# Two fused transformer blocks on one core: v rows of the gathered experts also in the empty weight ring, more weight spreads, own sum banks for tile 1, later reads

## The diff under test

- `SPILL`: from expert 62 on, v rows may also land in the weight ring, four to a slot: in slots 0 and 1 up to expert 168 and in slot 2 up to 246. `rotate` chooses the buffer that has rested longest. The ring's loads for the second block wait until the last such row has been summed.
- From expert 76 on there are 16 diagonals instead of 8.
- The sum of tile 1 goes to banks 6 and 7; the products of the second block's first tile move to banks 2 and 3, and the read of the sum of tile 0 from expert 1 to 14 of tile 1.
- TensorE's products of the second block and ScalarE's reads of them move to later experts, with 6 experts between product and read.
- VectorE's pieces: the routing step has 23 pieces instead of 22, of which the last three come at 27 to 29 of each 32 experts; the first tile's input, the tables and the additions move to other experts. Each dot product also waits for the diagonal of 16 experts before.

```diff
...
+SPILL = {2: (62, 246), 1: (62, 168), 0: (62, 168)}
...
-SUM_BANK = 2
...
+SPILL_LAST = {2: ("turn", ("ada", 11, 0)), 1: ("group", ("wqb", 7)), 0: ("group", ("wq", 11))}
+ND, MORE_DIAG = 8, 76
...
-META_AT, META_READ = 33, 36
-H0_AT, H0_READ = (37, 40), (40, 43)
-U0_AT = {47: 0, 50: 1, 53: 2, 56: 3}
-Q20_AT = {62: 0, 65: 1, 68: 2, 71: 3}
-COLUMN_LAG = 3
-LN0_AT = {96: 0, 98: 1, 100: 2, 102: 3}
+READ_LAG = 6
+META_AT = 43
+H0_AT = (50, 51)
+U0_AT = {58: 0, 62: 1, 66: 2, 70: 3}
+Q20_AT = {76: 0, 80: 1, 84: 2, 88: 3}
+LN0_AT = {84: 0, 88: 1, 92: 2, 96: 3}
...
-    NARROW.update({("u0", _i): (6, 7), ("q20", _i): (6, 7), ("k20", _i): (0, 1)})
+    NARROW.update({("u0", _i): (2, 3), ("q20", _i): (2, 3), ("k20", _i): (0, 1)})
...
+def rotate(first, more):
+
+
+    at, before, turn = [], [], []
+    last, uses = {}, {}
+    for e in range(TT * EXPERTS):
+        places = first + [k for lo, hi, ks in more if lo <= e < hi for k in ks]
+        k = min(places, key=lambda k: (last.get(k, -1), k))
+        at.append(k)
+        before.append(last.get(k))
+        turn.append(uses.get(k, 0))
+        last[k], uses[k] = e, uses.get(k, 0) + 1
+    return at, before, turn
+
+
+V_AT, V_BEFORE, V_TURN = rotate(list(range(NV)), [(lo, hi, range(NV + 4 * r, NV + 4 * r + 4))
+                                                  for r, (lo, hi) in sorted(SPILL.items())])
+SPILL_DONE = {r: 1 + max(e for e in range(TT * EXPERTS) if (V_AT[e] - NV) // 4 == r) for r in SPILL}
+D_AT, D_BEFORE, _ = rotate(list(range(ND)), [(MORE_DIAG, TT * EXPERTS, range(ND, 2 * ND))])
+
+
+def sum_bank(e):
+
+    return 2 if e < EXPERTS else 6
+
+
...
-        u_rows, v_rows = rows[:, 0:NU, :], rows[:, NU:NU + NV, :]
+        u_rows = rows[:, 0:NU, :]
+
+        def v_row(e):
+
+            k = V_AT[e]
+            if k < NV:
+                return rows[:, NU + k, :]
+            return ring[:, (k - NV) // 4, D * ((k - NV) % 4):D * ((k - NV) % 4 + 1)]
...
-        diag = modr[:, 0:D].rearrange("p (s n) -> p s n", s=8)
+        diag = [modr[:, P * i:P * (i + 1)] for i in range(ND)]
+        diag += [vec[:, 2 * D + P * i:2 * D + P * (i + 1)] for i in range(ND)]
...
-        v_full = [sem(f"v_full{i}") for i in range(NV)]
+        v_full = [sem(f"v_full{i}") for i in range(NV + 4 * RING)]
...
-                if c == LAST_ADA + 3:
+                if c == LAST_ADA + 1:
...
+                if c in (LAST_ADA + 1, LAST_ADA + 2):
+                    sp.wait_ge(flag("expert_summed"), SPILL_DONE[SLOT[c]])
+                if c == LAST_ADA + 3:
...
-                r, k, slot = e // ROUTE, e % ROUTE, e % NV
-                if e >= NV:
-                    pool.wait_ge(flag("expert_summed"), e - NV + 1)
+                r, k, slot = e // ROUTE, e % ROUTE, V_AT[e]
+                if V_BEFORE[e] is not None:
+                    pool.wait_ge(flag("expert_summed"), V_BEFORE[e] + 1)
+                elif slot >= NV:
+                    kind, last = SPILL_LAST[(slot - NV) // 4]
+                    if kind == "turn":
+                        turn_wait(pool, *last)
+                    else:
+                        group_wait(pool, *last)
...
-                    v_rows[:, slot, :], None, T["peer_v"],
+                    v_row(e), None, T["peer_v"],
...
-                slot = e % NV
-                pe.wait_ge(v_full[slot], 16 * (e // NV + 1))
+                pe.wait_ge(v_full[V_AT[e]], 16 * (V_TURN[e] + 1))
...
-                    mm = pe.matmul(psum[:, SUM_BANK + half, :], diag[:, e % 8, :],
-                                   v_rows[:, slot, 512 * half:512 * (half + 1)],
+                    mm = pe.matmul(psum[:, sum_bank(e) + half, :], diag[D_AT[e]],
+                                   v_row(e)[:, 512 * half:512 * (half + 1)],
...
-            pe.wait_ge(flag("sum_read"), 1)
...
+                    pe.wait_ge(flag("sum_read"), 1)
...
-                if e >= 8:
-                    act.wait_ge(flag("expert_summed"), e - 7)
-                act.activation(diag[:, e % 8, :], ident[:, :], ACT.Copy,
+                if D_BEFORE[e] is not None:
+                    act.wait_ge(flag("expert_summed"), D_BEFORE[e] + 1)
+                elif D_AT[e] >= ND:
+                    group_wait(act, "ada", 11)
+                act.activation(diag[D_AT[e]], ident[:, :], ACT.Copy,
...
-                if e - 1 in LN0_AT:
-                    i = LN0_AT[e - 1]
+                if e - READ_LAG in LN0_AT:
+                    i = LN0_AT[e - READ_LAG]
...
-                if e == 70:
+                if e == 92:
+                    read_wait(act, "ada", 11)
...
-                if e == 26:
+                if e == 29:
...
-                if e == META_READ:
+                if e == META_AT + READ_LAG:
...
-                if e in H0_READ:
-                    to_features("h0", 0, META, parts=(H0_READ.index(e),))
-                if e - COLUMN_LAG in U0_AT:
-                    read_columns("u", 0, U0_AT[e - COLUMN_LAG])
-                if e - COLUMN_LAG in Q20_AT:
-                    read_columns("q2", 0, Q20_AT[e - COLUMN_LAG])
+                if e - READ_LAG in H0_AT:
+                    to_features("h0", 0, META, parts=(H0_AT.index(e - READ_LAG),))
+                if e - READ_LAG in U0_AT:
+                    read_columns("u", 0, U0_AT[e - READ_LAG])
+                if e - READ_LAG in Q20_AT:
+                    read_columns("q2", 0, Q20_AT[e - READ_LAG])
...
-                if e == 76:
+                if e == 68:
...
-                if e == 94:
+                if e == 88:
...
+                elif i == 20:
...
-                elif i == 20:
-                    dve.reciprocal(rsm[:, 2 + h0:2 + h1], rsm[:, 2 + h0:2 + h1])
...
+                    dve.reciprocal(rsm[:, 2 + h0:2 + h1], rsm[:, 2 + h0:2 + h1])
+                elif i == 22:
...
-            ROUTE_PIECES, FIRST_NEXT = 22, 6
+            ROUTE_PIECES, FIRST_NEXT = 23, 6
+            PIECE_AT = {k: k for k in range(20)}
+            PIECE_AT.update({27: 20, 28: 21, 29: 22})
...
+                if e >= TOPK:
+                    dve.wait_ge(flag("diag_full"), e - TOPK + 1)
...
-                if e < ROUTE_PIECES // 2:
-                    route_piece(1, 2 * e)
-                    dve.drain()
-                    route_piece(1, 2 * e + 1)
+                if e < (ROUTE_PIECES + 1) // 2:
+                    for i in range(2 * e, min(2 * e + 2, ROUTE_PIECES)):
+                        dve.drain()
+                        route_piece(1, i)
...
-                if r and r + 1 < STEPS and k < ROUTE_PIECES:
-                    route_piece(r + 2, k)
+                if r and r + 1 < STEPS and k in PIECE_AT:
+                    route_piece(r + 2, PIECE_AT[k])
...
-                    last = tt(peer_out[:, sl], psum[:, SUM_BANK + half, :], gate2[:, sl], ALU.mult)
+                    last = tt(peer_out[:, sl], psum[:, sum_bank(EXPERTS * t) + half, :], gate2[:, sl],
+                              ALU.mult)
...
-                if e - 10 in ADA_AT:
-                    add_mod(ADA_AT[e - 10])
+                if e - 24 in ADA_AT:
+                    add_mod(ADA_AT[e - 24])
...
-                if e == 1:
+                if e == 14:
...
-                if ROUTE_PIECES <= e < ROUTE_PIECES + 9:
-                    first_tile_input(e - ROUTE_PIECES)
-                if 88 <= e < 93:
-                    s5_argument_piece(e - 88)
+                if 21 <= e < 27:
+                    first_tile_input(e - 21)
+                if 40 <= e < 43:
+                    first_tile_input(e - 34)
+                if 80 <= e < 85:
+                    s5_argument_piece(e - 80)
...
-                if 120 <= e < 126:
-                    table_piece(0, e - 120)
+                if 122 <= e < 128:
+                    table_piece(0, e - 122)
...
```

More of the change, by code:

```diff
@@ L2093, in route_piece @@
                         pick[:, 1, cols]).then_inc(flag("idx_ready"), 1)
+                elif i == 20:
                     dve.wait_ge(flag("top_exp"), n + 1)
                     dve.tensor_reduce(rsm[:, 2 + h0:2 + h1], top[:, hs, :], X, ALU.add)
-                elif i == 20:
+                elif i == 21:
                     dve.reciprocal(rsm[:, 2 + h0:2 + h1], rsm[:, 2 + h0:2 + h1])
-                elif i == 21:
+                elif i == 22:
                     tt(expert_gate[:, r % 2, cols].rearrange("p (h k) -> p h k", k=TOPK), top[:, hs, :],
                        over(rsm[:, 2 + h0:2 + h1], 2, TOPK), ALU.mult).then_inc(flag("gate_ready"), 1)
-            ROUTE_PIECES, FIRST_NEXT = 22, 6
+            ROUTE_PIECES, FIRST_NEXT = 23, 6
+            PIECE_AT = {k: k for k in range(20)}
+            PIECE_AT.update({27: 20, 28: 21, 29: 22})
             def dot_expert(e):
```

## The computation

```python
def peer(h, wq, subkeys, u_tab, v_tab):
    ...
    q = (xt @ wq).reshape(T, PEER_HEADS, 2, PEER_HALF)
    sc = jnp.einsum('thpd,hpkd->thpk', q, subkeys).astype(jnp.float32)
    vals, ids = lax.top_k(sc, PEER_TOPK)
    ...
    top, pos = lax.top_k(cand, PEER_TOPK)
    idx = jnp.take_along_axis(cid, pos, axis=-1)
    g = jax.nn.softmax(top, axis=-1).astype(h.dtype)
    ...
        u = jnp.take(u_tab, ic, axis=0)
        a = jnp.einsum('chkd,cd->chk', u, xc)
        wgt = gc * jax.nn.gelu(a)
        vv = jnp.take(v_tab, ic, axis=0)
        return jnp.einsum('chk,chkd->cd', wgt, vv)
    ...

def first_block(x, c, positions, ...):
    ...
        h2 = modulate(rmsnorm(x, norm2_g[l]), shift2, scale2)
        x = x + gate2[:, None, :] * peer(h2, peer_wq[l], peer_subkeys[l], peer_u[l], peer_v[l])
    return x

def second_block(x, meta_tokens, ln0_g, ln0_b, w_in, b_in, ...):
    ...
    h = _layer_norm(jnp.concatenate([meta, x], axis=1), ln0_g, ln0_b)
    ...
        p = h @ w_in[layer] + b_in[layer]
        u_s5, q, k, v, o_pre, i_pre, f_pre, g_s5, g_m = _split_columns(p)
        ...
```

## The kernel as it stood

| | before |
|---|---|
| median of 3 runs | 1366.93 us (1364.39 to 1367.92) |
| profiled execution, own time | 1368.26 us |
| its span | 1366.5 us |
| TensorE busy | 1222.6 us (89%) |
| VectorE busy | 866.6 us (63%) |
| GpSimd busy | 522.7 us (38%) |
| moved by DMA | 397.32 MB, mean 291 GB/s |
| u gathers, 256, TensorE's expert products, 1024 | 11.1 us to landing, 498.6 us busy |

### Profiler output for the unedited kernel

The page is one execution under the profiler, slowest core; times in us unless marked ns, Lnnn a source line. Parts: engine busy times, 40 slices in busy tenths (PEclk is TensorE's granted clock), DMA queues, the critical chain, the costliest instruction groups (busy, mean ns, idle before and its releaser), DMA issues.

```text
span 1366.5 us, 14256 instructions
## 1 busy us (share of the span) xinstructions
PE 1222.6 (89%) x4539; PEld 642.7 (47%) x4539; DVE 866.6 (63%) x1726; ACT 425.2 (31%) x1126; POOL 522.7 (38%) x578
## 2 busy tenths in 40 slices
PE   7999989999887877777898777899999999999997
PEld 2676545665322222223453222663444445999443
DVE  2446488575575766777667678478997343677335
ACT  2212344333343343443434434322115111222000
POOL 1000067665677777777777777002111000000000
PEclk9999999999999999999999999999999999999999
DMA  9897599999999999999999999363333344354450
GB/s 347 287 329 276 176 353 408 405 406 405 403 409 409 409 409 409 408 407 409 407 396 408 410 400 407 119 246 123 123 123 124 107 156 165 141 182 146 168 182 31
DMA packets 130794, 397.32 MB, mean 291 GB/s; under 512 B 10380, under 2 KB 11788, under 8 KB 130463
## 3 DMA queue, kind: packets, MB, share of 16 engines
q0 software_dynamic: 74448, 271.09, 50.2%
q1 hardware_dynamic: 54404, 120.14, 24.4%
q10 hardware_dynamic: 1868, 5.18, 1.1%
HBM read 395.32 MB, written 1.05 MB: 290 GB/s over the span
## 4 chain that ended last, share of the span: by engine, by line
PE 46%; DMA 24%; DVE 10%; POOL 10%; issue 5%; DVEq 3%; ACT 1%; ACTq 0%; POOLq 0%
DMA gathered<-in_peer_u_dram,expert_idx 21%; PE psum L668 18%; PE psum L1264 6%; PE psum L1303 6%; PE psum L980 6%; POOL gathered L577 5%; POOL gathered L591 5%; DVE work L1765 3%; DVE gathered L2110 3%; DMA gathered<-in_peer_v_dram,expert_idx 2%; DVE work L2399 2%; PE psum L776 2%; DMA weight_ring<-in_w_in_dram 2%; PE psum L695 1%; PE psum L750 1%
## 5 line engine op out<-in xcount | busy, mean ns | idle before, releaser
L980 PE MATMUL psum<-gathered,modr 128*128 128x512 f32 x1024 | 498.6, 617 | 115.6 <-DMA gathered<-in_peer_v_dram,expert_idx 97.5
L2110 DVE CUSTOM_DVE_ANT_0 gathered<-gathered,psum 128x1024 f32<-128x1024 f32 x256 | 312.2, 1220 | 180.1 <-DMA gathered<-in_peer_u_dram,expert_idx 178.8
L980 PEld LDWEIGHTS psum<-gathered,modr 128*128 128x128 f32 x1024 | 179.5, 191 | 412.4 <-DMA gathered<-in_peer_v_dram,expert_idx 246.5
L577 POOL DMA_INDIRECT gathered<-in_peer_u_dram,expert_idx x256 | 251.4, 982 | 273.8 <-DVE expert_idx L1773 167.9
L591 POOL DMA_INDIRECT gathered<-in_peer_v_dram,expert_idx x256 | 242.2, 946 | 80.8 <-issue 70.6
L668 PE MATMUL psum<-weight_ring,featT 128*128 128x512 f32 x384 | 171.3, 600 | 1.7 <-ACT featT L1355 1.7
L1518 ACT ACTIVATE gel<-dots 128x1 f32<-128x1 f32 x256 | 51.5, 201 | 284.5 <-DVEq L2112 284.3
L1765 DVE TENSOR_TENSOR work<-work 128x1088 f32<-128x1088 f32 (+4 forms) x107 | 99.9, 950 | 26.2 <-ACT work L1618 18.1
L668 PEld LDWEIGHTS psum<-weight_ring,featT 128*128 128x128 f32 x384 | 71.5, 191 | 91.9 <-issue 89.7
L668 PE MATMUL psum<-featT,weight_ring 128*128 128x128 f32 (+2 forms) x768 | 107.8, 296 | 3.0 <-ACT featT L1355 1.5
L668 PEld LDWEIGHTS psum<-featT,weight_ring 128*128 128x128 f32 x768 | 100.7, 191 | 18.6 <-issue 11.5
(11 more groups left out here) (365 smaller groups left out, 1374.4 us busy)
## 6 DMA issues: line engine op xcount, KB each, us to landing
weight_ring<-in_w_in_dram SPq DMA_DIRECT2D x13, 2048.0 KB, 8.7
weight_ring<-in_ada_w_dram SPq DMA_DIRECT2D x10, 2048.0 KB, 17.4
weight_ring<-in_w_up_dram SPq DMA_DIRECT2D x8, 2048.0 KB, 8.4
weight_ring<-in_w_down_dram SPq DMA_DIRECT2D x8, 2048.0 KB, 7.8
weight_ring<-in_peer_wq_dram SPq DMA_DIRECT2D x3, 2048.0 KB, 12.5
gathered<-in_ada_w_dram SPq DMA_DIRECT2D x2, 2048.0 KB, 14.5
gathered<-in_w_in_dram SPq DMA_DIRECT2D x2, 2048.0 KB, 13.5
gathered<-in_peer_u_dram,expert_idx POOLq DMA_INDIRECT x256, 11.1
```

The lines of the kernel that those rows point to most:

```text
L577: pool.indirect_dma_start(u_rows[:, slot, :], None, T["peer_u"], bass.IndirectOffsetOnAxis(ap=expert_idx[:, r % 2, k:k + 1], axis=0),).the ...
L980: mm = pe.matmul(psum[:, SUM_BANK + half, :], diag[:, e % 8, :], v_rows[:, slot, 512 * half:512 * (half + 1)], start=(e % EXPERTS == 0), s ...
L2110: dve.tensor_tensor_reduce(u_rows[:, slot, :], u_rows[:, slot, :], h2_rows[t], 1.0, 0.0, ALU.mult, ALU.add, dots[:, col:col + 1])
```

## A guess before measuring

The expert stage was taken as bound by DMA; of a 4.0 us ceiling (1.1 + 0.4 + 2.5) the spill could reach 2.9 us, and about 1.4 us was taken, giving 1365.5 us, between 1361.0 and 1369.5.

## Measured

About level: a run takes 0.42% more time than it did.

| | before | after |
|---|---|---|
| median | 1365.45 us (15 runs, 1362.97 to 1368.87) | 1371.56 us (15 runs, 1368.58 to 1374.84) |
| ratio, 95% interval | | 1.0042 (1.003 to 1.0053) |
| profiled execution, own time | 1368.26 us | 1368.23 us |
| its span | 1366.5 us | 1366.5 us |

What follows compares the result with a forecast made beforehand.

Steps and rivals of the forecast that it cites:

- the moved loads were counted as neutral: Expert stage: no byte is removed, the second block's first loads only move to a later part of the same stage.
- its sum of what DMA lacks of 409 GB/s: Expert stage, 202 to 850 us: three windows lack 1.1 + 0.4 + 2.5 = 4.0 us of DMA's best rate.
- The gain of the room: Expert stage: the spill can act on 2.9 us of DMA's lack, of which about 1.4 us was taken.
- the ceiling: Expert stage: the gain is at most what DMA lacks of its best rate, 4.0 us.
- The 8.8 us of GpSimd's waits for TensorE: Before v gathers: 24 waits, none over 1.0 us, nearly all hidden by queued work, partly ahead of expert 62.
- The way to the slower side: 514 to 850 us: VectorE's pieces delay dot products, 406 falls to 400 GB/s, costing 5 us; slower had chance 0.13.
- The waits for dot products: Expert stage: GpSimd waits 60.1 us for VectorE's dot products, for u buffers, of which there are still five.
- The stage's end: End of expert stage: it ends when the last v rows land, TensorE adding only about 4 us behind them.

## Afterwards

### Why the prediction was wrong

The forecast was no change beyond 0.3%, 1365.5 us between 1361.0 and 1369.5. The kernel takes 1371.56 us against 1365.45 us, 0.42% more.

**The main cause.** The v rows in the weight ring oblige two 2 MB loads of the second block to wait until about expert 165, at 622 us instead of 292 us. Before, their bytes kept the DMA engines at 408 GB/s in a stretch where TensorE, loaded with the last query groups, scores and modulation at experts 40 to 58, is busy nearly throughout. Now the rate from 322 to 346 us is 350 GB/s, GpSimd waits there for TensorE, and the loads take their 10 us from the gathers later. That this costs the time is shown: holding the loads alone, in the kernel before, gave 1.0029 of its time (until expert 70) and 1.0036 (until 150); the changed kernel with its loads early and no row in the ring gave 1.001. That TensorE makes the hole is shown too: with the loads held until expert 70 but 24 of TensorE's products left out of that stretch, the kernel took 1.0007 of before, at 409 GB/s.

The profiles split the cost in two. The stage's length, read in each from the first dot product to the landing of the last v rows, and from there to VectorE's start on the sum:

| kernel | to the last v rows | from there to the sum |
|---|---|---|
| before | 686.2 us | 4.0 us |
| before, loads held until expert 70 | 689.8 us | 5.4 us |
| before, loads held until expert 150 | 690.9 us | 5.4 us |
| before, held until 70, 24 products left out | 686.8 us | 4.0 us |
| changed, loads early, no row in the ring | 688.6 us | 4.0 us |
| changed, loads held, no row in the ring | 690.9 us | 5.4 us |
| changed | 690.0 us | 5.4 us |

In the kernel before, the hold costs 3.6 to 4.7 us up to the last v rows and 1.4 us behind them, where TensorE's last eight products run at a lower clock. In the changed kernel without rows in the ring it costs 2.3 us and 1.4 us, beside 2.3 us (688.6 against 686.2) that the other parts of the change cost in this profile; the timed runs give them 0.1%, or 1.4 us, with up to 0.2% in the interval. Each row is one profile, and how far two profiles of one kernel differ was not measured, so the split is an estimate.

**The step that failed: the moved loads were counted as neutral.** The prediction said that no byte is removed and the loads only move to a later part of the same stage, so the DMA limit stays what it was. In its sum of what DMA lacks of 409 GB/s, the window from 202 to 346 us lacks 3 GB/s, or 1.1 us, and the change leaves it alone. After the change this window lacks 13 GB/s (396), or 144 x 13/409 = 4.6 us: 3.5 us more, in a term that the prediction put at no change. Bytes are conserved, idle time is not. A rate of 408 GB/s in a window says that the engines were busy, not that the gathers made them so. Of 19.41 MB moved in 298 to 346 us before, 3.91 MB were the loads:

```profile
DMA packets 6192, 19.41 MB, mean 404 GB/s; under 512 B 503, under 2 KB 503, under 8 KB 6190
## 3 DMA queue, kind: packets, MB, share of 16 engines
q0 software_dynamic: 4249, 15.48, 81.7%
q1 hardware_dynamic: 1941, 3.91, 21.2%
```

A fifth of the bytes in a stretch where TensorE is busy 45.3 of 48 us were loads that the change takes away. The prediction averaged this stretch in a window of 144 us and never asked whose bytes they were. The Trainium skill, in "DMA: Bandwidth & Descriptors", section "Issuing engines are not separate DMA queues", says that DMAs started by the sync or the gpsimd engine run on the same 16 DMA engines and interleave. The trace agrees: with both queues in use the gathers advanced 8 experts (40 to 48) in 29.4 us, by the starts of the dot products, 291.38 to 320.81 us, and in 20.5 us, 291.09 to 311.54 us, in the changed kernel without the loads.

**The gain of the room did not come.** The prediction put the ceiling at 4.0 us, what DMA lacked of 409 GB/s, the part that room for v rows could reach at 2.9 us, and the gain at 1.4 us. The whole change without its v rows in the ring, the loads held alike, took 1.0043 of before, and the whole change 1.0042. In their profiles, from expert 64 to the last v rows, both take 513.2 to 513.3 us. The ceiling held, but the 1.4 us taken out of it were nothing. The Trainium skill, in "Perfetto Trace Analysis", section "Roofline", names about 435 GB/s in sum as the bound of a core's 16 DMA engines when only one core of a pair is active. Windows of 12 us in this case reach 410 to 411 GB/s, which lies below it.

**The 8.8 us of GpSimd's waits for TensorE.** The prediction held them to be hidden and partly ahead of expert 62, where the spill begins. Both held, but it took the number for fixed. It was small because the loads delayed the u rows first. With the loads gone it grew to 15.9 us, of which 10.4 us lie in 300 to 346 us, at v rows of experts before 62. The new room opens at 347.53 us, behind the stretch that needed it. Elsewhere the room did shorten these waits, 5.5 us in all against 8.6 us in the kernel with held loads and no room, and won no time by it: that part was hidden.

**The way to the slower side was the wrong one.** It was named as VectorE's regrouped pieces delaying dot products, at 1372 us. The time came near to that by luck, from another cause. It needed a rate of 400 GB/s from 514 to 850 us, and the rate there was 407. The waits for dot products went from 60.1 to 62.1 us, and to 66.5 us in the changed kernel with early loads and no row in the ring. All the parts of the change but the loads and the room together, VectorE's among them, are worth 0.1% (1368.21 against 1366.85 us, interval 1.0 to 1.002). Which of them makes this 0.1%, if it is more than noise, wasn't tried.

**The stage's end.** The prediction had about 4 us of TensorE behind the last rows. It became 5.4 us, with a granted clock of 0.93 in the mean of 850 to 874 us; the same 5.41 us stand in all four profiles of kernels that held the loads and kept all of TensorE's work, and 3.9 to 4.0 us in the three with the loads early and in the one with 24 products left out. So these 1.4 us go with the hole in the stretch, 500 us earlier, but by what way stays open. How idle TensorE was just before doesn't tell the cases apart: from 862 to 870 us it was busy 4.39 of 8 us in the changed kernel and 4.25 of 8 us with the loads early, where the clock stayed at 1.00.

### What to carry to other kernels

Before a load is moved, look at whose bytes fill the DMA engines in the stretch that it leaves, and which engine sets the pace there. In a stage bound by DMA on average, an early load may be what covers a stretch bound by TensorE; its place is worth as much as the hole that it fills, here 3.4 us (held until expert 70) to 4.8 us (until 150) for 4 MB. Room that opens behind the busy stretch of the engine in question won nothing here; room that is open before it was not tried. What the room takes from others is its price, to be counted before its gain.

### What the runs showed of the hardware

- A fall of TensorE's clock can hide a cost of this size in one profile. Both profiled spans were 1366.5 us, with VectorE's start on the sum 3.9 us later and 3.9 us won behind it, where 1050 to 1100 us had a granted clock of 0.93 in one and 1.00 in the other. The kernel with held loads and no spill, otherwise alike behind the stage, had 0.93 there again and a span of 1372.1 us.
- After loads of 4.19 MB among saturated gathers, 8 experts (168 to 176 after the change) took 32.1 us instead of 20.5: 11.6 us, against 10.3 us for the bytes at 409 GB/s. TensorE had less to do meanwhile (6.37 of 12 us busy from 634 to 646 us), and its granted clock was 0.87 in that window and 0.72 from 646 to 658 us. Whether that fall cost anything wasn't tried; the DMA rate stayed at 401 to 403 GB/s.
